# A hybrid decoder step: compression's first pages inside the projection, the input norm at its head, paced residual reads, and decode outputs folded per batch

## The diff under test

The prepare stage is dissolved: its work becomes a class whose parts the projection's engines call at their head, first for tokens 0 to 511, then for tokens 512 to 1023, and the first chunk of the first weight tile is multiplied between the two. The decoded tokens' norm goes through one transposed tile. The page table, the compression's first-layer matrix w1 (now loaded into both halves of the partitions) and the 64 pages of the first round are issued inside the projection; the pages once its last matmul is done. The three reads of the residual become 24 reads of one feature tile each, each waiting for one unit more. Each decode batch's product is copied out by VectorE and added to a 128 x 64 accumulator by a matmul with a folding matrix, so that the masking, the reduction and the transpose behind the last batch are dropped.

```diff
-def stage_prepare(nc, m, ps, io):
-    with Stage(nc, "prep") as ctx:
...
+class Prepare:
...
+    def load_x(self, sp, i):
+        sp.dma_start(self.x[:, 2 * i:2 * i + 2, :], self.io["x_prompt"][0, 2 * P * i:2 * P * (i + 1), :]
+                     .rearrange("(t p) d -> p t d", p=P)).then_inc(self.x_loaded[i], 16)
...
+        pool.wait_ge(self.const_loaded, 16)
+        for old, new in (("cache_win_k", "win_k_sample"), ("cache_win_v", "win_v_sample")):
+            pool.dma_start(io[new][0, :, 0:WIN - 1].rearrange("b t g d -> b (t g d)"),
+                           io[old][0, :, 1:WIN].rearrange("b t g d -> b (t g d)")).then_inc(self.win_copied, 16)
...
+    def act_start(self, act):
+        act.wait_ge(self.xs_loaded, 16)
+        act.activation(self.junk[0:DEC, :], self.xs[:], ACT.Square, accum_out=self.sums[0:DEC, NB:NB + 1]).then_inc(self.squares, 1)
+        self.act_squares(act, 0, 4)
+        self.act_root(act, 2)
+        self.act_root(act, 0)
+        act.wait_ge(self.ln_turned, 1)
+        act.activation(self.m.lnT[:], self.ps[:, 7, 0:36], ACT.Copy).then_inc(self.ln_ready, 1)
+        self.act_squares(act, 4, 6)
+    def act_hi(self, act, h):
+        act.wait_ge(self.ln_ready, 1)
+        for kt in range(KT):
+            u = 8 * h + kt
+            act.wait_ge(self.turned, u + 1)
+            act.activation(self.m.hi[:, kt, 512 * h:512 * h + 512], self.ps[:, 3 + u % 4, :], ACT.Copy,
+                           scale=self.m.lnT[:, kt:kt + 1]).then_inc(self.hi_done, 1)
...
+    def dve_scale(self, dve, h):
+        self.dve_rstd(dve, h)
+        for t in range(4 * h, 4 * h + 4):
+            dve.tensor_scalar(self.x[:, t, :], self.x[:, t, :], self.rstd[:, t:t + 1], None, ALU.mult).then_inc(self.scaled, 1)
...
+    def dve_lo(self, dve, h):
+        for kt in range(KT):
+            u, cols = 8 * h + kt, slice(512 * h, 512 * h + 512)
+            dve.wait_ge(self.hi_done, u + 1)
+            dve.scalar_tensor_tensor(self.m.lo[:, kt, cols], self.ps[:, 3 + u % 4, :], self.m.lnT[:, kt:kt + 1],
+                                     self.m.hi[:, kt, cols].bitcast(F32), ALU.mult, ALU.subtract).then_inc(self.lo_done, 1)
...
+    def pe_turn(self, pe, h):
+        pe.wait_ge(self.scaled, 4 * h + 5)
+        for kt in range(KT):
+            u = 8 * h + kt
+            if u >= 4:
+                pe.wait_ge(self.lo_done, u - 3)
...
+                last = pe.transpose(self.ps[:, 3 + u % 4, i * P:(i + 1) * P], self.x[:, 4 * h + i, kt * P:(kt + 1) * P], self.m.c("ident"))
+            last.then_inc(self.turned, 1)
...
+    def pe_wait_chunk(self, pe, t):
+        pe.wait_ge(self.lo_done, 8 if t == 0 else 16)
+        if t == 2:
+            pe.wait_ge(self.xs_lo, 1)
...
+class FirstPages:
+    SHARES = {"sp": (0, 24), "act": (24, 20), "pool": (44, 20)}
+        self.slab = m.place("slab0_pages", [P, 73, P], F32, m.A)
+        self.slots = self.slab[:].rearrange("p q (g d) -> p (q g) d", g=G)
+        self.w1 = m.place("w1_k", [P, HD, HD], F32, m.M + 4 * TOK * 4)
...
+    def load_table(self, sp):
+        sp.dma_start(self.table[:], self.io["page_table"].rearrange("(a b) n -> a (b n)", a=1)).then_inc(self.table_loaded, 16)
+    def load_w1(self, sp):
+        for h in range(2):
+            sp.dma_start(self.w1[h * HD:(h + 1) * HD], self.io["cmp_w1_k"][0]).then_inc(self.w1_loaded, 16)
+    def load_pos(self, sp):
+        for h in range(2):
+            sp.dma_start(self.slots[h * HD:(h + 1) * HD, 144, :], self.io["cmp_pos_k"][0]).then_inc(self.pos_loaded, 16)
+    def load(self, eng, who):
+        first, count = self.SHARES[who]
+        eng.wait_ge(self.table_loaded, 16)
+        load_pages(self.nc, eng, self.table, first, count, self.io["cache_cmp_k"][0],
+                   lambda k: self.slab[:, first + k:first + k + 1, :], self.pages_loaded[who])
 def stage_project(nc, m, ps, io, early):
...
+            inp.load_x(sp, 0)
+            inp.load_ident(sp)
+            inp.load_x(sp, 1)
             for n, c in enumerate(COLUMNS):
                 w.load(sp, n, n % 2, raw_src[:, :, c:c + P])
+                if n == 0:
+                    inp.load_x(sp, 2)
+                    inp.load_x(sp, 3)
+                    inp.load_const(sp)
+            early.load_table(sp)
+            sp.wait_ge(gated, 12)
+            early.load_w1(sp)
+            sp.wait_ge(w.tile_done, 3 * len(COLUMNS) + 6)
+            early.load_pos(sp)
+            early.load(sp, "sp")
...
+            inp.pe_start(pe)
+            inp.pe_turn_decoded(pe)
+            inp.pe_turn(pe, 0)
             for turn, slot in slots:
+                if turn == 0 and slot < 3:
+                    inp.pe_wait_chunk(pe, slot)
                 w.multiply_chunk(pe, 4 * turn + slot // 3, slot % 3)
+                if turn == 0 and slot == 0:
+                    inp.pe_turn(pe, 1)
...
+            inp.act_start(act)
             w.round_hi(act, 0, 0, 0)
+            inp.act_decoded(act)
+            inp.act_hi(act, 0)
+            inp.act_squares(act, 6, 8)
+            inp.act_root(act, 1)
+            inp.act_hi(act, 1)
...
+            early.load(act, "act")
...
+            inp.dve_scale_decoded(dve)
+            inp.dve_scale(dve, 0)
+            inp.dve_norm_decoded(dve)
             w.reduce_lo(dve, 0, 0, 0)
+            inp.dve_lo_decoded(dve)
+            inp.dve_lo(dve, 0)
+            inp.dve_scale(dve, 1)
+            inp.dve_lo(dve, 1)
+            inp.dve_casts(dve)
...
+            inp.pool_part(pool)
...
+            pool.wait_ge(w.tile_done, 3 * len(COLUMNS) + 6)
+            early.load(pool, "pool")
...
+            pool.wait_ge(inp.win_copied, 32)
 def stage_cache(nc, m, ps, io, early):
...
-            sp.dma_start(table[:], io["page_table"].rearrange("(a b) n -> a (b n)", a=1)).then_inc(table_loaded, 16)
-            sp.dma_start(w1[0][0:HD], io["cmp_w1_k"][0]).then_inc(w1_loaded[0], 16)
-            for h in range(2):
-                sp.dma_start(slab[0][h * HD:(h + 1) * HD, 144, :], io["cmp_pos_k"][0]).then_inc(pos_loaded[0], 16)
-            sp.wait_ge(table_loaded, 16)
-            load_round(sp, "sp", 0)
...
-            pool.wait_ge(table_loaded, 16)
-            load_round(pool, "pool", 0)
...
+        o_rows = [m.place(f"dec_out_rows{i}", [P, P], F32, W + 512 * i) for i in range(2)]
+        fold = m.place("dec_fold", [P, ROWS], F32, W + 1024)
...
-            common = ps[0:ROWS, 4, 0:P]
+            features = ps[:, 4, 0:ROWS]
             for c in range(4):
-                pe.matmul(common, pT[:, 20 + c, :], m.vcs[:, c, :], start=(c == 0), stop=False)
+                pe.matmul(features, m.vcs[:, c, :], pT[:, 20 + c, :], start=(c == 0), stop=False, skip_group_check=True)
             for w, v in enumerate((m.sv_tok, m.wv_tok)):
-                pe.matmul(common, pnT[:, w, :], v[0:DEC, NB, :], start=False, stop=(w == 1))
+                pe.matmul(features, v[0:DEC, NB, :], pnT[:, w, :], start=False, stop=False, skip_group_check=True)
+            def fold_rows(b):
+                rows = slice(b * NH, (b + 1) * NH)
+                pe.wait_ge(rows_out, b + 1)
+                return pe.matmul(features[:, rows], o_rows[b % 2][:], fold[:, rows], start=False, stop=True, skip_group_check=True)
+            pe.wait_ge(fold_ready, 2)
             for b in range(DEC):
                 wait_loaded(pe, v_loaded, b % 4, b // 4 + 1)
+                if b >= 2:
+                    pe.wait_ge(rows_out, b - 1)
                 for i in range(20):
                     e = i % 2
-                    last = pe.matmul(ps[e * ROWS:(e + 1) * ROWS, 5 + b // 4, (b % 4) * P:(b % 4 + 1) * P], pT[:, i, :],
+                    last = pe.matmul(ps[e * ROWS:(e + 1) * ROWS, 5 + b % 2, 0:P], pT[:, i, :],
                                      pages[b % 4][:, i, :], start=(i < 2), stop=(i >= 18))
                 last.then_inc(v_used, 1)
-            pe.wait_ge(out_dve, 5)
-            pe.transpose(ps[:, 3, 0:ROWS], o_row[:], m.c("ident")[0:ROWS, 0:ROWS]).then_inc(out_turned, 1)
+                if b:
+                    fold_rows(b - 1)
+            fold_rows(DEC - 1).then_inc(folded, 1)
...
-            act.wait_ge(table_loaded, 16)
-            load_round(act, "act", 0)
...
-            for i in range(2):
-                act.wait_ge(v_used, 4 * i + 4)
-                act.activation(o_odd[:, 4 * i:4 * i + 4, :], ps[ROWS:P, 5 + i, :].rearrange("p (b f) -> p b f", f=P), ACT.Copy).then_inc(odd_out, 1)
+            act.wait_ge(folded, 1)
+            for h in range(R, NH):
+                act.activation(m.mixT[(h % 2) * HD:(h % 2 + 1) * HD, 4 + h // 2, SEQ:TOK], ps[HD:P, 4, h:ROWS:NH], ACT.Copy).then_inc(placed, 1)
...
-            out = Steps(out_dve)
-            for i in range(2):
-                dve.wait_ge(odd_out, i + 1)
-                out.done(dve.tensor_tensor(o_sum[:, 4 * i:4 * i + 4, :], o_odd[:, 4 * i:4 * i + 4, :],
-                                           ps[0:ROWS, 5 + i, :].rearrange("p (b f) -> p b f", f=P), ALU.add))
```

(190 more changed lines are left out.)

20 lines of the change are left out of this document (9 added, 11 removed).

## The computation

```python
# 1024 prompt tokens, 8 sample tokens (one per batch), d_model 1024, all in float32
def mix_inputs(x, pos, ln_w, w_in):
    h = rmsnorm(x, ln_w)
    parts = jnp.split(h @ w_in, ...)           # w_in: 1024 x 3352; retention, queries, keys, values, gates
...
def compress(rows, pos_emb, w1, w2):           # 64 rows of a cache block become one row
    blk = rows[:, :nb * CMP_BLOCK].reshape(B, nb, CMP_BLOCK, G, d) + pos_emb[:, None, :]
    h = jax.nn.gelu(jnp.einsum('bnlgd,ldf->bngf', blk, w1))
    return jnp.einsum('bngf,fd->bngd', h, w2)
def gather_pages(pool, page_table):            # 8 batches x 16 pages of 128 rows
    return pool[page_table].reshape(DB, NP * PAGE_SIZE, NSA_KV_HEADS, HEAD_DIM)
...
# decode: o = gate0 * compressed + gate1 * selected + gate2 * window attention, for 8 batches x 8 heads
...
def finish(x, ret_y, nsa_y, w_o, ln_post_mix, ln_pre_ffn, w_up, w_down, ln_post_ffn):
    mix = jnp.concatenate([ret_y, nsa_y], -1) @ w_o
    h = x + rmsnorm(mix, ln_post_mix)
    f = jnp.square(jax.nn.relu(rmsnorm(h, ln_pre_ffn) @ w_up)) @ w_down
    return h + rmsnorm(f, ln_post_ffn)
```

## Baseline

| | |
|---|---|
| time, median of three runs | 1860.34 us |
| time of the profiled execution | 1858.16 us |
| its span in the profile | 1856.3 us |
| TensorE matmuls (PE) busy | 1711.2 us, 92% of the span |
| VectorE (DVE) busy | 845.9 us, 46% |
| ScalarE (ACT) busy | 619.5 us, 33% |
| GpSimd (POOL) busy | 137.1 us, 7% |
| DMA, mean over the span | 80 GB/s |
| mean granted TensorE clock | 0.97 of full speed |

### Profiler output for the unedited kernel

One profiled execution on the slowest core, in us unless ns is written; L12 is line 12 of the kernel. 1 busy time (PEld: TensorE's weight loads), 2 busy tenths in 40 slices (PEclk: granted clock), 3 DMA queues, 4 the chain that ended last, 5 costly groups with the idle time before them and its releaser, 6 DMA issues. The chain is left out here.

```text
span 1856.3 us, 29581 instructions
## 1 busy us (share of the span) xinstructions
PE 1711.2 (92%) x11649; PEld 1516.0 (82%) x11649; DVE 845.9 (46%) x1612; ACT 619.5 (33%) x1193; POOL 137.1 (7%) x236
## 2 busy tenths in 40 slices
PE   3999999994899669999989999999999999999897
PEld 2989989994784555555549889999999999999897
DVE  4466352132016356767876675322332233233366
ACT  5223322210011136666655554201320232023243
POOL 1000000004243300000000110000000000000000
PEclk8999999997899779999999999999999999999899
DMA  7111111125876510000007533211111111111544
GB/s 274 48 47 47 35 47 41 46 57 122 212 211 174 154 29 1 1 1 1 1 17 219 172 117 92 69 46 47 46 46 46 46 52 52 46 46 46 159 132 142
DMA packets 215436, 147.93 MB, mean 80 GB/s; under 512 B 13213, under 2 KB 205090, under 8 KB 214978
## 3 DMA queue, kind: packets, MB, share of 16 engines
q1 hardware_dynamic: 179970, 98.33, 18.8%
q0 software_dynamic: 12288, 37.21, 6.4%
q10 hardware_dynamic: 23040, 10.50, 2.2%
HBM read 133.71 MB, written 16.47 MB: 81 GB/s over the span
## 5 line engine op out<-in xcount | busy, mean ns | idle before, releaser
L1977 PE MATMUL psum<-act_hi,whi 128*128 128x344 f32 x960 | 310.4, 323 | 8.9 <-DVE wlo L2096 5.6
L1977 PE MATMUL psum<-act_hi,wlo 128*128 128x344 f32 x960 | 307.6, 320 | 0.0
L1977 PE MATMUL psum<-act_lo,whi 128*128 128x344 f32 x960 | 307.6, 320 | 0.0
L2096 DVE TENSOR_TENSOR wlo<-wraw,whi 128x1024 fp32r<-128x1024 f32 x111 | 136.0, 1226 | 264.5 <-ACT whi L1993 264.3
L1977 PE MATMUL psum<-hidden_hi,whi 128*128 128x344 f32 x768 | 247.3, 322 | 8.7 <-issue 8.7
L1977 PE MATMUL psum<-hidden_lo,whi 128*128 128x344 f32 x768 | 245.9, 320 | 0.0
L1977 PE MATMUL psum<-hidden_hi,wlo 128*128 128x344 f32 x768 | 245.9, 320 | 0.0
L1993 ACT ACTIVATE whi<-wraw 128x1024 fp32r<-128x1024 f32 x111 | 117.3, 1057 | 349.6 <-PE psum L1977 333.1
L231 PE MATMUL psum<-act_hi,whi 128*128 128x344 f32 x648 | 214.1, 330 | 8.9 <-DVE wlo L263 8.9
L231 PE MATMUL psum<-act_hi,wlo 128*128 128x344 f32 x648 | 207.6, 320 | 0.0
L231 PE MATMUL psum<-act_lo,whi 128*128 128x344 f32 x648 | 207.5, 320 | 0.0
(11 more groups left out here) (369 smaller groups left out, 2473.0 us busy)
## 6 DMA issues: line engine op xcount, KB each, us to landing
wraw<-in_w_down SPq DMA_DIRECT2D x48, 512.0 KB, 3.6
wraw<-in_w_up SPq DMA_DIRECT2D x40, 512.0 KB, 4.0
wraw<-in_w_in SPq DMA_DIRECT2D x27, 512.0 KB, 3.6
wraw<-in_w_o SPq DMA_DIRECT2D x23, 512.0 KB, 4.1
h_features<-mixed_then_h POOLq DMA_DIRECT2D x24, 172.0 KB, 2.4
h_again<-h_features POOLq DMA_DIRECT2D x3, 1376.0 KB, 11.3
x_rows<-in_x_prompt SPq DMA_DIRECT2D x4, 1024.0 KB, 9.6
dec_pages<-in_cache_sel_k SPq DMA_DIRECT2D x64, 64.0 KB, 3.0
```

Source lines behind the costliest of these rows:

```text
L1977: last = pe.matmul(ps[:, u % 3, 0:TN], wt[:, kt, :], xt[:, kt, cols], start=(kt == 0 and i == 0), stop=(kt == KT - 1 and i == 2))
L2096: dve.tensor_tensor(m.wlo[p % 2][:], wraw[raw_slot[p]][:], m.whi[p % 2][:].bitcast(F32), ALU.subtract).then_inc(lo_ready, 1)
```

## Measured

Change in run time: -1.8%.

The changed kernel takes 1828.12 us (median of four runs, 1825.27 to 1830.02) against 1861.41 us for the kernel before, measured beside it: a ratio of 0.9816, 95% interval 0.98 to 0.9832. The span of the profiled execution is 1825.2 us against 1856.3 us, 31.1 us less.

What follows compares the result with a forecast made beforehand. TensorE's matmuls were taken to set the time nearly everywhere (92% of the span), so gains came from its idle stretches: 10, 5, 4 and 10 us, summing to 29 us, or 1831 us, expected between 1821 and 1844 us.

Steps and rivals of the forecast that it cites:

- Head: Projection's start: norming only the first four row tiles first starts the first chunk near 27 us instead of 43.69; 10 us.
- Projection to compression: TensorE's 29.8 us wait for the first pages: earlier issue and w1 moved away, less a later wait; 5 us.
- Decode's end: End of the decode stage: a copy and small matmul replace mask multiplication, a 1.86 us reduction and a transpose; 4 us.
- Tail: Last units: residual reads in one-tile pieces fit between weight loads, ending a 14.93 us hold-up and 8.7 us idle; 10 us.

## Afterwards

### Why the prediction was right, and which of its steps were not

Forecast were 1831 us and four gains on TensorE's idle stretches, 10, 5, 4 and 10 us; measured were 1828.1 us, and 8.7, 8.2, 4.7 and 10.5 us by the traces. The main cause of the outcome is that TensorE, busy for 92% of the span before, has four idle stretches cut: the profiled span fell by 31.1 us while its matmuls stayed at 1711 and 1713 us busy. Taken back one at a time, the norm's new place cost 7.3 us, the early pages and w1 together 5.8 us, the fold 4.0 us and the pacing of the residual's reads 11.9 us, together 29 of the 33.3 us between the medians.

- **Head, 10 us forecast, 8.7 us measured.** The mechanism was as told: the first chunk was put near 27 us and came at 26.73 us, the second near 38 us and came at 38.94 us. Of the 17.0 us by which the first chunk starts earlier, the second keeps 10.4 us (38.94 against 49.34 us), because the second half of the input passes VectorE only after the first, and the third keeps 8.7 us (44.38 against 53.11 us), because the second chunk's matmuls took 5.4 us at a granted clock of 0.69 instead of 3.8 us at 1.00. With the norm put back as a stage of its own, the projection's last transposes came at 439.83 us instead of 431.02 us. In the traces of the five other runs that keep the new head they came at 428.90 to 431.07 us, so the head is worth 8.7 to 10.9 us, and the 10 us lie within that.
- **Projection to compression, 5 us forecast, 8.2 us measured: this step failed.** The first round of compression was to begin some 9 us earlier, with its pages issued right behind the last matmul and w1's megabyte out of their way; 5 us were counted, because the barrier moves behind the page issues and TensorE was to wait for the second round's pages. The early pages gave almost nothing: with them issued in the cache stage again, the first product came only 1.4 us later, at 455.24 us, and the kernel was not slower (1825.4 us). Issued early they had all landed by 450.4 us, but the barrier ended at 452.3 us, behind a drain of GpSimd from 445.89 to 451.17 us, and a copy of prompt rows that the first product needs came only behind it. The gain is w1: with its 1 MB load taken back to the head of the stage as well, the stretch grew by 6.3 us, to 30.45 us, with TensorE waiting for pages. And there was no wait for the second round: counted from the last transposes its pages were issued not 4 us earlier but 0.6 us later (25.0 against 24.4 us, on the sync queue), and the last of them landed at 473.7 us, but the first round of products, to which the prediction gave no duration, took 20.6 us, to 474.4 us. The wait was missed by 0.7 us only.
- **Decode's end, 4 us forecast, 4.7 us measured.** With masking, reduction and transpose put back, the stretch from the probabilities' transposes to the attention stage was 46.3 us instead of 41.3 us, and the kernel took 1832.1 us.
- **Tail, 10 us forecast, 10.5 us measured.** The 8.7 us of idle time and the low clock after it are gone: over the first 8 of the last 24 units (1735 to 1775 us before, 1714.5 to 1744 us after) the granted clock rose from 0.87 to 1.00. That the pieces fit between the weight loads only because they are paced is shown by releasing all 24 at once: a weight load took 13.86 us, TensorE stood idle for 6.8 us, and the kernel took 1840.0 us. While both queues had work they moved equally many packets (490 and 492 in 6 us of the kernel before), the residual's of 3.9 KB and the weights' of 0.5 KB.
- **Not forecast at all.** The stretch of the decode keys became 2.8 us longer, 69.2 to 72.0 us, and the attention stage with the tail's beginning 1.8 us shorter. The first goes with the granted clock. Busy times by engine over its first 20 us (PE, PEld, DVE, ACT, POOL, each with its instructions, then granted clock, DMA share, GB/s), in the kernel before, in the changed one, and in the one with the first pages issued in the cache stage:

```profile
551.90:571.90 20.00, 17.04 (x80) 8.24 (x80) 11.38 (x23) 4.47 (x16) 8.40 (x15) 0.91 0.58 164
```

```profile
535.00:555.00 20.00, 17.21 (x66) 7.68 (x64) 9.79 (x20) 4.47 (x16) 5.84 (x11) 0.74 0.46 132
```

```profile
536.70:556.70 20.00, 17.21 (x77) 8.31 (x77) 10.87 (x22) 4.48 (x16) 7.66 (x14) 0.83 0.53 149
```

In nearly the same busy time TensorE gets through 66 matmuls at a mean clock of 0.74, 77 at 0.83 and 80 at 0.91. The traces of all eight kernels fall into three groups: clock 0.91, stretch 69.2 and 69.3 us; 0.83, 69.7 and 70.0 us; 0.74, 71.7 to 72.0 us. Why the clock rises later in one kernel than in another, behind the same matmuls and the same idle times, these runs don't show.

So the sum of 29 us came near the trace's 31.1 us partly because errors met: 3.2 us too little at the boundary, 0.7 and 0.5 us at the decode's end and in the tail and 1.8 us around the attention, against 1.3 us too much at the head, in this trace, and the 2.8 us that went with the clock.

### What to carry to other kernels

Ahead of a stage that begins with a burst of loads, look first for what does not depend on the stage before it (here 1 MB of weights in the burst) and move that; moving the burst itself across a barrier gains little where its issues, or the drain of an engine that issued some of them, then hold up the barrier and what stands behind it. Reads that are needed late should be released by the progress of the work and not all at once: cut into pieces but released together they held up the weights as the three large reads did. And a queue that issues earlier does not have to be waited for later: put the duration of the work that comes first, read from its first and last instruction, beside the time at which the queue's transfers land.

### What the runs showed of the hardware that was not expected

The barrier behind the early pages is held up by one engine. Each engine closes its part of a stage with a DRAIN instruction. In the changed kernel, at the end of the projection (instruction, count, shortest/median/longest ns, start):

```profile
L505 POOLq DRAIN  x1: 5279/5279/5279, 445.9 to 445.9; - x1
L505 SPq DRAIN  x1: 128/128/128, 447.8 to 447.8; - x1
```

In the kernel with the first pages issued in the cache stage:

```profile
L505 POOLq DRAIN  x1: 3668/3668/3668, 424.6 to 424.6; - x1
```

The sync queue's last page issue ended at 447.79 us and its drain took 0.13 us; GpSimd's drain ran from 445.89 to 451.17 us, and the next stage began at 452.28 us, 1.1 us behind it. In the three other runs with early pages GpSimd's drain took 4.9 to 5.4 us. With the pages issued late it took 3.67 us, but ended at 428.27 us, ahead of the projection's last transposes, and the next stage began 1.2 us behind the last instruction (432.75 to 433.90 us). GpSimd's drain ended 3.2 us behind the sync queue's, so early pages on its queue held the barrier by about 3 us (an estimate from these two ends); no run issues the early pages without that queue, and what GpSimd does in its drain the traces don't show.

The granted clock differs between traces at the same place of the same instructions: over the first 45 us it was 0.92 in the changed kernel's trace, 0.96 in the run with the first pages and the page table's load in the cache stage, and 1.00 in the run with the pages and w1 there, and the projection's last transposes came at 431.02, 429.97 and 428.90 us. Matmuls at the low level (1.2 GHz) followed each other at about 0.29 us and at the high one (2.4 GHz) at about 0.16 us, at the head and behind the 8.7 us of idle time in the tail of the kernel before. The Trainium skill, in "TensorE: Matmul & The Clock Gate", "Part 1: The HAM clock gate", says that the low rate is the default and that activity lifts it; these traces agree, with the low level behind each of those idle times. A difference of one or two microseconds between two traces is therefore read only after their granted clocks.
